# Expert weights in three transfers of 4 MB, where six of 2 MB came

### What is the reference?

```python
D_MODEL = 1024; SEQ = 512; N_EXPERTS = 32; TOP_K = 4; D_FF = D_MODEL
def clamped_swiglu(hu):
    gate, lin = hu[..., :D_FF], hu[..., D_FF:]
    gate = jnp.minimum(gate, SWIGLU_LIMIT)
    lin = jnp.clip(lin, -SWIGLU_LIMIT, SWIGLU_LIMIT)
    return gate * jax.nn.sigmoid(SWIGLU_ALPHA * gate) * (lin + 1.0)
...
    def expert_block(args):
        tok, e = args
        xb = xf[tok]
        act = clamped_swiglu(xb @ w1[e] + b1[e])     # w1: 32 x 1024 x 2048, f32
        return act @ w2[e] + b2[e]                   # w2: 32 x 1024 x 1024, f32
```

### Which lines change?

The first layer's weights of an expert come in two transfers of 4 MB, each two of the former quarters, and the second layer's in one of 4 MB. Each waits until the last part of what it overwrites has been read: the second or fourth quarter of `up`, and the whole of `down`. TensorE waits for a first-layer half ahead of k = 0 and k = 4, and for the whole second layer ahead of `down`. The count of bytes, the order of the pieces, the layout in SBUF and the matmuls are unchanged. The first two experts, loaded before the loop, are cut in the same way.

```diff
+        def w1d(par, m):
+            return w1t(par)[:, 4 * m:4 * m + 4, :].rearrange("p (c j) n -> p c j n", j=2)
+
+        def w2d(par):
+            return w2t(par).rearrange("p (c j) n -> p c j n", j=2)
...
-                    for c in range(4):
-                        sp.wait_ge(w1_read, 4 * last + c)
-                        sp.dma_start(w1t(par)[:, 2 * c:2 * c + 2, :],
-                                     I["w1"][bass.ds(e, 1), c * QD:(c + 1) * QD, :]
-                                     .rearrange("e (p j) n -> p (e j) n", j=2)).then_inc(w1_full[par][c], 16)
-                    for c in range(2):
-                        sp.wait_ge(w2_read if c == 0 else y_done, last)
-                        sp.dma_start(w2d(par, c),
-                                     I["w2"][bass.ds(e, 1), 2 * c * QD:2 * (c + 1) * QD, :]
-                                     .rearrange("e (c p j) n -> p (e c) j n", c=2, j=2)).then_inc(w2_full[par][c], 16)
+                    for m in range(2):
+                        sp.wait_ge(w1_read, 4 * last + 2 * m + 1)
+                        sp.dma_start(w1d(par, m),
+                                     I["w1"][bass.ds(e, 1), 2 * m * QD:2 * (m + 1) * QD, :]
+                                     .rearrange("e (c p j) n -> p (e c) j n", c=2, j=2)).then_inc(w1_full[par][m], 16)
+                    sp.wait_ge(y_done, last)
+                    sp.dma_start(w2d(par), I["w2"][bass.ds(e, 1), :, :]
+                                 .rearrange("e (c p j) n -> p (e c) j n", c=4, j=2)).then_inc(w2_full[par], 16)
...
-                    if k % 2 == 0:
-                        pe.wait_ge(w1_full[par][k // 2], (at_place // 2) * 16 + 16)
+                    if k % 4 == 0:
+                        pe.wait_ge(w1_full[par][k // 4], (at_place // 2) * 16 + 16)
...
+                pe.wait_ge(w2_full[par], (at_place // 2) * 16 + 16)
                 for k in range(KT):
-                    if k % 4 == 0:
-                        pe.wait_ge(w2_full[par][k // 4], (at_place // 2) * 16 + 16)
...
-                    if k == 3:
-                        last.then_inc(w2_read, 1)
                 last.then_inc(y_done, 1)
```

More of the change, by code:

```diff
@@ L335, in build @@
         added = sem("added")
-        w1_full = [[sem(f"w1_full{par}{c}") for c in range(4)] for par in range(2)]
-        w2_full = [[sem(f"w2_full{par}{c}") for c in range(2)] for par in range(2)]
+        w1_full = [[sem(f"w1_full{par}{m}") for m in range(2)] for par in range(2)]
+        w2_full = [sem(f"w2_full{par}") for par in range(2)]
         slots_ready, list_done, list_step, list_ready = (sem("slots_ready"), sem("list_done"),
@@ L342, in build @@
         up_done, y_done = sem("up_done"), sem("y_done")
-        w1_read, w2_read = sem("w1_read"), sem("w2_read")
+        w1_read = sem("w1_read")
         gat_ready, sig_ready, hid_step, act_ready = sem("gat_ready"), sem("sig_ready"), sem("hid_step"), sem("act_ready")
@@ L375, in build, with w1v, w2v @@
         block = ctx.enter_context(nc.Block())
[L377 to L384, removed]
+        def w1v(e, m):
+            return I["w1"][e, 2 * m * QD:2 * (m + 1) * QD, :].rearrange("(c p j) n -> p c j n", c=2, j=2)
+        def w1d(par, m):
+            return w1t(par)[:, 4 * m:4 * m + 4, :].rearrange("p (c j) n -> p c j n", j=2)
+        def w2v(e):
+            return I["w2"][e].rearrange("(c p j) n -> p c j n", c=4, j=2)
+        def w2d(par):
+            return w2t(par).rearrange("p (c j) n -> p c j n", j=2)
         @block.sync
@@ L410, in _ @@
             sp.wait_ge(stick_ready, ROUNDS)
-            for c in range(2):
-                sp.dma_start(w1t(0)[:, 2 * c:2 * c + 2, :], w1v(0, c)).then_inc(w1_full[0][c], 16)
+            sp.dma_start(w1d(0, 0), w1v(0, 0)).then_inc(w1_full[0][0], 16)
             sp.dma_start(wr, I["w_router"].rearrange("(k p) e -> p k e", p=P)).then_inc(rout_in, 16)
@@ L420, in _ @@
             sp.wait_ge(oT_done, HF)
-            for c in range(2, 4):
-                sp.dma_start(w1t(0)[:, 2 * c:2 * c + 2, :], w1v(0, c)).then_inc(w1_full[0][c], 16)
+            sp.dma_start(w1d(0, 1), w1v(0, 1)).then_inc(w1_full[0][1], 16)
             sp.wait_ge(mix_kept, 1)
-            for c in range(2):
-                sp.dma_start(w1t(1)[:, 2 * c:2 * c + 2, :], w1v(1, c)).then_inc(w1_full[1][c], 16)
+            sp.dma_start(w1d(1, 0), w1v(1, 0)).then_inc(w1_full[1][0], 16)
             for t in range(TT):
@@ L436, in _ @@
             sp.dma_start(xfd[Q * T:Q * T + P, :], stage[1][:, 0:QD]).then_inc(xf_out[TT - 1], 16)
-            for c in range(2):
-                sp.dma_start(w2d(0, c), w2v(0, c)).then_inc(w2_full[0][c], 16)
+            sp.dma_start(w2d(0), w2v(0)).then_inc(w2_full[0], 16)
             sp.wait_ge(h_out, 16 * (TT + 1))
@@ L443, in _ @@
             sp.wait_ge(xg_in[0], 16)
[L444 to L447, removed]
+            sp.dma_start(w1d(1, 1), w1v(1, 1)).then_inc(w1_full[1][1], 16)
+            sp.dma_start(w2d(1), w2v(1)).then_inc(w2_full[1], 16)
             with sp.Fori(1, NE // 2) as i:
```

### What did one profiled run look like?

How to read it: one execution, slowest core, us unless ns; L and a number is a source line. 1 busy time by engine, 2 the same in 40 slices (tenths; PEclk the granted TensorE clock), 3 DMA queues, 4 the chain that set the end, 5 groups by cost and what they waited for, 6 DMA issues and landing times.

```text
span 1445.4 us, 36666 instructions
## 1 busy us (share of the span) xinstructions
PE 1309.0 (91%) x13312; PEld 631.0 (44%) x13313; DVE 662.1 (46%) x2249; ACT 286.8 (20%) x571; POOL 288.3 (20%) x456
## 2 busy tenths in 40 slices
PE   4999998889558998899999999998899899999992
PEld 3656665544323443344444444443344344444441
DVE  2014334633544555355555555554355455555555
ACT  3002224411111111111111111221121111111111
POOL 5400000000012222122222222222122222222221
PEclk9999999799679999899999999999999999999997
DMA  8520003336467999999999998999999999999994
GB/s 315 152 51 1 1 0 115 124 116 262 167 248 292 416 420 416 421 416 417 416 416 419 417 418 315 378 410 417 421 416 417 422 417 418 418 417 416 416 416 172
DMA packets 59808, 459.65 MB, mean 318 GB/s; under 512 B 8420, under 2 KB 8804, under 8 KB 27012
## 3 DMA queue, kind: packets, MB, share of 16 engines
q1 hardware_dynamic: 51220, 436.63, 73.1%
q0 software_dynamic: 8176, 22.36, 5.9%
q10 hardware_dynamic: 384, 0.26, 0.1%
HBM read 440.72 MB, written 18.51 MB: 318 GB/s over the span
## 4 chain that ended last, share of the span: by engine, by line
PE 83%; DMA 9%; DVE 4%; issue 2%; ACT 1%; POOL 0%; SPq 0%; DVEq 0%; POOLq 0%; ACTq 0%
PE PS L1489 36%; PE PS L1516 18%; DMA sb_arena<-in_w 7%; PE PS L1196 4%; PE PS L1202 4%; PE PS L1386 4%; PE PS L1526 2%; PE PS L1199 2%; PE PS L1200 2%; PE PS L1464 1%; PE PS L1369 1%; PE PS L1532 1%; PE PS L1496 1%; PE PS L1298 1%; PE PS L1247 1%
## 5 line engine op out<-in xcount | busy, mean ns | idle before, releaser
L1489 PE MATMUL PS<-sb_arena,sb_work 128*32 128x512 f32 x5184 | 585.2, 602 | 36.4 <-DMA sb_arena<-in_w 29.8
L1489 PEld LDWEIGHTS PS<-sb_arena,sb_work 128*32 128x32 f32 x5184 | 174.0, 111 | 397.9 <-issue 347.0
L1516 PE MATMUL PS<-sb_arena,sb_work 128*32 128x256 f32 x5184 | 296.5, 380 | 4.6
L1099 DVE TENSOR_SCALAR sb_work<-PS 128x256 f32<-128x256 f32 x81 | 34.4, 425 | 398.0 <-PE PS L1496 398.0
L1516 PEld LDWEIGHTS PS<-sb_arena,sb_work 128*32 128x32 f32 x5184 | 166.2, 110 | 111.1 <-issue 19.4
L755 ACT ACTIVATE sb_work<-PS 128x256 f32<-128x256 f32 x81 | 31.1, 384 | 811.0 <-PE PS L1526 811.0
L1112 DVE TENSOR_SCALAR sb_work<-PS,sb_gates 32x256 f32<-32x256 f32 x324 | 155.0, 478 | 10.0 <-PE PS L1516 0.7
L522 POOL TENSOR_TENSOR sb_sm<-sb_sm 128x1 f32<-128x1 f32 x85 | 16.9, 199 | 691.5 <-DVE sb_gidx L1090 691.5
L1067 DVE TENSOR_SCALAR sb_slots<-sb_ca,sb_b,sb_rk 128x128 bf16<-128x128 f32 x344 | 97.2, 373 | 64.6 <-issue 64.6
L531 POOL DMA_INDIRECT accd<-sb_work,sb_sidc x81 | 111.1, 1371 | 12.5 <-issue 0.9
L753 ACT ACT_TABLE_LOAD x81 | 103.9, 1283 | 1.4
(11 more groups left out here) (242 smaller groups left out, 1153.8 us busy)
## 6 DMA issues: line engine op xcount, KB each, us to landing
sb_arena<-in_w SPq DMA_DIRECT2D x192, 2048.0 KB, 20.0
sb_arena<-in_w_in SPq DMA_DIRECT2D x6, 2048.0 KB, 21.5
sb_arena<-in_x SPq DMA_DIRECT2D x8, 512.0 KB, 7.0
sb_arena<-in_w_out SPq DMA_DIRECT2D x2, 2048.0 KB, 11.5
accd<-sb_arena SPq DMA_DIRECT2D x4, 512.0 KB, 6.8
xfd<-sb_arena SPq DMA_DIRECT2D x4, 512.0 KB, 5.0
sb_arena<-accd SPq DMA_DIRECT2D x4, 512.0 KB, 5.2
out<-sb_arena SPq DMA_DIRECT2D x4, 512.0 KB, 2.7
```

Source lines behind the costliest of these rows:

```text
L1489: last = mm(PS[group(c), b, :].rearrange("p (a n) -> p a n", a=2), xT[:, k % 2, group(k // 2)], w[:, k, :, c, :], start=k == 0, stop=False)
L1516: last = mm(PS[group(n), 4, 0:QD], actT[:, k % 2, group(k // 2)], w[:, k, n * QD:(n + 1) * QD], start=False, stop=k == KT - 1)
```

### What were the times without the change?

| | before |
|---|---|
| time, median of 3 | 1446.72 us (1446.48 to 1447.47) |
| the profiled execution's own time | 1447.24 us |
| its span in the trace | 1445.4 us |
| PE busy | 1309.0 us (91%) |
| DMA mean over the span | 318 GB/s, 459.65 MB |
| DMA in the expert stage, from 480 to 1400 us | 412 GB/s, share 1.00 |
| matmuls of `up` (L1489) | 585.2 us, idle ahead of them 36.4, most of it ended by the weights' transfers |
| matmuls of `down` (L1516) | 296.5 us, idle ahead of them 4.6 |
| weight transfers | 192 of 2048 KB, median 20.0 us from issue to landing |

### Did it help?

Run time went up by 1.0%.

The changed kernel takes 1463.34 us (median of 4 runs, 1463.1 to 1465.72), the kernel before 1447.1 us (4 runs, 1446.48 to 1450.38): a ratio of 1.0104, 95% interval 1.009 to 1.0118. It is slower by about 15 us by this ratio, 16.2 us by the two medians, the way that was forecast, and 2.3 us above the top of the range. The profiled execution took 1463.29 us.

A forecast was written before the change was run, and what follows sets the result against it. TensorE and the transfers were taken to bound the expert stage in turns. Terms of 1.7 + 3.5 + 1.7 + 3.5 = 10.4 us, with 2 us allowed back, led to 1455 us, range 1449.5 to 1461 us.

The forecast's parts named there:

- The starved products end later: At the late `up` products near 594 and 1147 us, more matmuls remain after the last arrival: 3.5 us extra each.
- Later issue at the two dry spells: Transfers issued at 464.32 and 897.30 us, where the queue had run dry, go 1.7 us later each.
- Up to 2 us given back by fewer boundaries: Over the 380 us that the transfers bound, fewer boundaries between transfers may return up to 2 us.
- The starvation near 1020 us adds nothing, as the transfers are continuous across it: At the starved product near 1020 us, transfers run without a pause, so it adds no time.

### Why the prediction had the sign right and the size too low

The main cause: TensorE has to wait for pieces twice as large, so that when an expert's first layer arrives late, half of its product is still to be done after the last byte, where it was a quarter. With transfers of 2 MB, as before the change, and only this wait made coarse (the coarse arrival), the kernel took 1458.52 us against 1448.58, a ratio of 1.0076 (1.006 to 1.0093): 10 to 11 us of the 15 to 16. The later issue alone (the coarse issue: a transfer starts only when two pieces have been read) made it 1455.65 against 1448.46 (1.0045, 1.0029 to 1.0061). Both together, still with 2 MB, gave 1.01 (1.0083 to 1.0117), and the change 1.0104 (1.009 to 1.0118): the cost is in the waits, and the size of a transfer has no share that these intervals can tell. In the profiled executions the time from the first `up` product to the end was 1048.08 us with both waits coarse and 2 MB, and 1047.65 in the changed kernel (1033.9 before). The two costs do not simply add: with the issue alone, the last sixteen matmuls of each late product also ran slowly (3.45 to 3.64 us for 1.92), and these are among the thirty-two that the coarse arrival leaves to the end.

Point by point, in the profiled executions. Three `up` products of the kernel before are starved, that is, TensorE waits for their weights: their last pieces land at 593.87, 1020.50 and 1147.36 us.

- **The starved products end later: right, with some luck in the size.** Forecast were 3.5 us each for the two that count, the first and the third, a choice between the full clock and the low one. After the last arrival 5.34 and 6.08 us of matmuls remained, where it was 1.92 at either: 3.4 and 4.2 us more. Thirty-two such matmuls take 3.64 us at full clock, so about half of this is the low clock after the pause. In the other kernels with the coarse arrival the same two products had 3.64 to 6.43 us left, 1.7 to 4.5 us more than before, so 3.5 could have been off by 1.8 us one way and 1.0 the other. Busy times by stretch of the changed kernel, the pause and the last starved product (length, each engine, granted clock, DMA share, GB/s):

```profile
1152.60:1159.60 7.00, 0.00 (x0) 0.00 (x1) 0.00 (x0) 0.00 (x0) 0.00 (x0) 0.87 0.99 399
1159.60:1163.20 3.60, 3.60 (x20) 0.97 (x24) 0.00 (x0) 0.00 (x0) 0.00 (x0) 0.50 1.00 426
1163.20:1165.50 2.30, 2.30 (x20) 0.44 (x14) 0.00 (x0) 0.00 (x0) 0.00 (x0) 0.70 0.99 420
```

  TensorE stood idle for 7 us, then ran at 0.50 of its clock, 1.2 in place of 2.4 GHz, and rose within the product. The Trainium skill, TensorE: Matmul & The Clock Gate, section HAM oscillation, describes this pattern: a wait for a transfer between groups of matmuls makes the next group start cold. The trace agrees at this product, with 0.50 in the rows just shown. It is not so at every wait: with the coarse arrival alone, the first starved product's last 32 matmuls took 3.64 us at a granted clock of 1.00, after 4.01 us of waiting.

- **Later issue at the two dry spells: right.** Forecast were 1.7 us each for the second layer's transfer near 464 us and the first layer's near 900 us. From the first `up` product to the last arrival at the first starved one, the changed kernel lost 1.67 us; from the end of that product to the issue near 900 us it lost 1.53. With the second layer alone put back as it was, only 0.31 us of the first of these was left.

- **Up to 2 us given back by fewer boundaries: wrong, it was mis-sized.** No row stood behind this term, and the arrivals of the quarters, evenly 4.9 us apart, spoke against it. The two 4 MB halves of the first starved product arrive 9.79 us apart (588.10 and 597.89); the 2 MB quarters before were 4.89 apart (588.98 and 593.87), 9.78 for two. From the issue that ends the dry spell near 900 us to the last arrival at the second starved product it took 123.20 us before, 122.79 after, and 122.75 with the same waits and 2 MB, so the 0.4 us that came back is not the size's. The Trainium skill, DMA: Bandwidth & Descriptors, section Anatomy of one DMA, fits a transfer issued from GpSimd as 2.0 us and its bytes over 436 GB/s, by which 4 MB would, as an estimate from that page, take 2 us less in one transfer than in two. Here SyncE issues the transfers and they stand behind one another in a queue, and the measured 9.79 against 9.78 us decides: nothing is saved.

- **"The starvation near 1020 us adds nothing, as the transfers are continuous across it": this step failed.** In the kernel before, the transfers were continuous, but with little to spare. Its last arrival at the second starved product, the first-layer issue at which the queue later ran dry, and the stretch of that dry spell:

```profile
1020.50 1.92 PE L1489 MATMUL PS<-sb_arena,sb_work 128*32 128x512 f32 x16 [1.27 <-DMA sb_arena<-in_w]
...
1088.15 5.48 SPq L455 DMA_DIRECT2D sb_arena<-in_w  x4
...
1100.00:1104.00 4.00, 4.00 (x44) 1.33 (x40) 0.79 (x3) 0.00 (x0) 1.57 (x2) 1.00 1.00 426
```

  After the change the second starved product ends 6.50 us after its last arrival, 4.6 us more than before, and TensorE carries this on to the reads that free the next buffer; the later issue adds 1.7. So the issue at 1088.15 us moved to 1103.00, by 14.85 us, and the arrivals only by 8.56. The queue ran dry where it had not: from 1100 to 1104 us the share of the DMA engines fell from 1.00 to 0.61 and their rate from 426 to 256 GB/s. The third starved arrival came 3.68 us later still. The way from the second starved product's last arrival to the third's, cut at this issue:

| us | before | coarse arrival alone | coarse issue alone | both, 2 MB | the change |
|---|---|---|---|---|---|
| second arrival to the issue | 67.65 | 71.00 | 71.07 | 74.05 | 73.94 |
| the issue to the third arrival | 59.21 | 56.62 | 56.57 | 56.86 | 56.60 |
| together | 126.86 | 127.62 | 127.64 | 130.91 | 130.54 |

  Either delay alone makes the issue some 3.4 us later, and 2.6 of these are taken up behind it: that much work, as an estimate from 59.21 and 56.60, the queue of the kernel before still had when the issue came. With both delays the issue is 6.3 us later, and only the same 2.6 us are taken up; 3.7 us come through. With the second layer alone put back as it was, the way took 128.59 us, between one delay and both.

- **2.35 us that no step had.** The first `up` product already starts that much later (413.85 us for 411.50), ahead of most of what the change touches. Two kernels of the experiments that are the kernel before up to this product, with two waits in a row in the expert stage, started it at 413.54 (the coarse arrival) and 411.72 us (both coarse). So most of it can come without the change. What sets it was not found: a group of 64 matmuls that starts near 28 us took 27.73 us before, at a granted clock of 1.00 from 20 to 40 us, and 29.43 in the changed kernel, at 0.91; but it took 30.52, at 0.83, in the kernel that started `up` at 411.72. Whether the 2.35 us stand in the changed kernel's median too is open; they are the size of the miss above the range.

The sum: 10.4 us of terms were forecast, and 1.67 + 3.42 + 1.53 + 4.16 = 10.8 were measured for them. Off by its allowance of 2 us for larger transfers, by 3.7 us for the new dry spell and by the early 2.35, the prediction came out 8 us low.

### What carries over to other kernels?

When buffers are handed over piece by piece, the size of a piece is the work that remains after a late arrival and the delay ahead of the next load; bytes per transfer, 2 or 4 MB here, made no difference that could be told in a queue that was kept full. When two engines are both near their bound, follow a delay round the loop: an event that costs nothing in the profile before, because a queue has slack there, can use up that slack when it grows. So measure the slack, and add all the delays that draw on it. And price what remains after a pause at the clock that the rows show after pauses, not at full speed.

### What did the runs show that was not expected?

- Two waits in a row ahead of a product, both long met, cost TensorE about 0.11 us for each block: 0.17 us of idle time ahead of `down`, and a block in 11.88 to 11.90 us for 11.78. With transfers of 2 MB and TensorE waiting for two at a time, letting both count on one semaphore, with one wait in place of two, took the kernel from 1464.9 to 1458.52 us, and from 1469.19 to 1462.79 with the coarse issue as well; the kernel before took 1448.46 us beside the first of each pair and 1448.58 beside the second.
- The clock after a short pause varies. With the issue alone made coarse, sixteen matmuls of a starved `up` product took 3.23 and 3.40 us after waits of 1.51 and 1.57 us for a transfer, but 1.92 us after waits of 1.67 and 1.51 at the next quarter of the same products. At the last quarters they took 3.45 to 3.64 us after 2.45 to 2.97 us of waiting, and 1.92 at the same places before, after 1.27 to 1.67.
